# Last norm's weights loaded elsewhere, a later turn of the last activation, and a tail that sums most expert rows during the last pass

**Profiler page.** One profiled execution on the slowest core, in us unless ns is written; L12 is line 12 of the kernel. 1 busy time (PEld: TensorE's weight loads), 2 busy tenths in 40 slices (PEclk: granted clock), 3 DMA queues, 4 the chain that ended last, 5 costly groups with the idle time before them and its releaser, 6 DMA issues.

```text
span 1422.5 us, 19628 instructions
## 1 busy us (share of the span) xinstructions
PE 1294.6 (91%) x7086; PEld 1014.6 (71%) x7086; DVE 810.0 (57%) x1184; ACT 685.2 (48%) x976; POOL 95.7 (7%) x82
## 2 busy tenths in 40 slices
PE   5999977789999999999999967778999999999994
PEld 1678744458688888888879844476888888888883
DVE  2322586753533323233343485836988898898883
ACT  5422442552622212223244452536877787787772
POOL 2200000003011100111110000020000000000001
PEclk9999979799999999999999988899999999999997
DMA  9752246006133322233213426175999999999992
GB/s 366 267 185 100 79 148 238 0 20 262 60 100 104 123 74 72 96 104 123 80 48 112 151 97 248 41 302 195 390 350 350 397 367 349 367 390 358 355 365 104
DMA packets 96591, 282.25 MB, mean 198 GB/s; under 512 B 8704, under 2 KB 10256, under 8 KB 96272
## 3 DMA queue, kind: packets, MB, share of 16 engines
q1 hardware_dynamic: 90880, 264.27, 51.7%
q0 software_dynamic: 3344, 11.53, 2.1%
q10 hardware_dynamic: 2304, 5.58, 1.0%
HBM read 270.86 MB, written 10.49 MB: 198 GB/s over the span
## 4 chain that ended last, share of the span: by engine, by line
PE 77%; DVE 10%; ACT 4%; DMA 4%; issue 3%; SPq 1%; POOL 0%; ACTq 0%; DVEq 0%; POOLq 0%
PE ps L711 13%; PE ps L713 13%; PE ps L712 13%; PE ps L1128 5%; PE ps L1130 5%; PE ps L1129 5%; PE ps L1142 3%; PE ps L1144 3%; PE ps L1146 3%; PE ps L688 2%; DMA raw<-in_w_mod 2%; PE ps L804 2%; PE ps L806 2%; PE ps L805 2%; DMA raw<-in_w_gu 1%
## 5 line engine op out<-in xcount | busy, mean ns | idle before, releaser
L599 DVE TENSOR_TENSOR wlo<-raw,whi 128x1024 fp32r<-128x1024 f32 (+2 forms) x271 | 349.3, 1303 | 288.1 <-ACT whi L594 286.9
L594 ACT ACTIVATE whi<-raw 128x1024 fp32r<-128x1024 f32 (+2 forms) x271 | 298.2, 1107 | 221.5 <-PE ps L713 136.8
L711 PE MATMUL ps<-hhi,whi 128*128 128x512 f32 (+1 forms) x736 | 275.7, 375 | 5.5 <-DVE hlo L1757 3.8
L712 PE MATMUL ps<-hlo,whi 128*128 128x512 f32 (+1 forms) x736 | 272.3, 370 | 0.0
L713 PE MATMUL ps<-hhi,wlo 128*128 128x512 f32 (+1 forms) x736 | 272.2, 370 | 0.0
L711 PEld LDWEIGHTS ps<-hhi,whi 128*128 128x128 f32 x736 | 138.4, 188 | 43.1 <-issue 13.1
L713 PEld LDWEIGHTS ps<-hhi,wlo 128*128 128x128 f32 x736 | 138.4, 188 | 26.6
L712 PEld LDWEIGHTS ps<-hlo,whi 128*128 128x128 f32 x736 | 138.6, 188 | 25.6
L599 DVE TENSOR_TENSOR xlo<-raw,xhi 128x1024 fp32r<-128x1024 f32 (+1 forms) x98 | 132.0, 1354 | 33.6 <-ACT xhi L594 31.5
L594 ACT ACTIVATE xhi<-raw 128x1024 fp32r<-128x1024 f32 (+1 forms) x98 | 113.9, 1166 | 42.4 <-PE ps L1146 25.7
L1128 PE MATMUL ps<-whi,hs_hi 128*128 128x512 f32 (+1 forms) x256 | 95.4, 373 | 1.9 <-issue 1.9
(11 more groups left out here) (296 smaller groups left out, 2044.9 us busy)
## 6 DMA issues: line engine op xcount, KB each, us to landing
raw<-in_w_gu SPq DMA_DIRECT2D x230, 512.0 KB, 5.7
raw<-in_w_dn SPq DMA_DIRECT2D x80, 704.0 KB, 8.3
raw<-in_w_mod SPq DMA_DIRECT2D x52, 512.0 KB, 4.9
raw<-in_w_fm SPq DMA_DIRECT2D x32, 512.0 KB, 3.5
mraw<-in_w_mod SPq DMA_DIRECT2D x24, 512.0 KB, 6.5
raw<-in_w_out SPq DMA_DIRECT2D x16, 512.0 KB, 4.2
raw<-in_w_tg SPq DMA_DIRECT2D x8, 512.0 KB, 3.5
nraw<-in_w_mod SPq DMA_DIRECT2D x8, 512.0 KB, 7.4
```

The source lines that it names most:

```text
L594: nc.scalar.activation(high(v)[:, 0:cols], src[:, 0:cols], ACT.Copy).then_inc(hi_ready, 1)
L599: nc.vector.tensor_tensor(low(v)[:, 0:cols], landed_in(v)[0][:, 0:cols], high(v)[:, 0:cols].bitcast(F32), ALU.subtract).then_inc(lo_ready, 1)
L711: nc.tensor.matmul(outp, whs, xh, start=first, stop=False)
L712: nc.tensor.matmul(outp, whs, xl, start=False, stop=False)
```

**Old kernel.**

| what | value |
|---|---|
| median of 3 runs | 1427.2 us |
| the profiled execution | 1424.27 us, span 1422.5 us |
| TensorE matmul busy | 1294.6 us (91%) |
| VectorE busy | 810.0 us (57%) |
| ScalarE busy | 685.2 us (48%) |
| GpSimd busy | 95.7 us (7%) |
| mean granted clock of TensorE | 0.961 of full speed |
| DMA | 282.25 MB, mean 198 GB/s |

**Task.**

```python
# last layer
xl = xl + g1 * yl                                   # output projection of the mixers
hl = rmsnorm(xl, norm2_g[l]) * (1 + sc2) + sh2
# moe_swiglu(hl)
logits = (t @ router).astype(F32)
top_v, top_i = lax.top_k(logits, TOP_K)
gates = jax.nn.softmax(top_v, axis=-1)
combine = jnp.sum(jax.nn.one_hot(top_i, N_EXPERTS) * gates[..., None], axis=1)
for e in range(N_EXPERTS):
    y = y + combine[:, e:e + 1] * swiglu(t, w_gu[e], w_down[e])
xl = xl + g2 * y
return rmsnorm(xl, final_norm_g)
```

**Patch.** Four of the eight norm3u units go into space that the mixers' tiles have left, as soon as those are done, and the other four are issued after the first five expert units. In each pass the turn of the last activation group and the gather of the next tokens each come one down unit later. In the tail, the rows of all passes but the last are fetched during the last pass, scaled by their gates and added on GpSimd; TensorE turns these sums with the identity matrix and adds the last pass's rows straight from ys with a matrix of weights (wlast). The zero fill of y_rows covers one more pass. The last scaling is one operation in place of two.

```diff
             if unit in norm3u:
                 e = norm3u.index(unit)
-                return traw[:, e, :], landed2[e % LU], EARLY_USES[e % LU] + 2 + e // LU
+                place_of = (traw0, traw1, traw, traw)[e // 2]
+                return place_of[:, e % 2 + (2 if e >= NU - 2 else 0), :], *((c_in, LU + 1) if e >= LU else
+                                                                              (landed2[e], EARLY_USES[e] + 2))
...
-            sp.wait_ge(split_used, V_OUT[1] + 1)
-            for unit in norm3u:
+            sp.wait_ge(yT_done, 2 * GT)
+            for unit in norm3u[:LU]:
                 dst, arrived, _count = mod_landed(unit[1], unit[2])
                 sp.dma_start(dst, source(unit)[0]).then_inc(arrived, 16)
...
                 elif r == R:
+                    sp.wait_ge(split_used, V_OUT[1] + 1)
+                    sp.wait_ge(mod_used, NORM3[1] + 1)
+                    for unit in norm3u[LU:]:
+                        dst, arrived, _count = mod_landed(unit[1], unit[2])
+                        sp.dma_start(dst, source(unit)[0]).then_inc(arrived, 16)
                     sp.wait_ge(htm_done, 2)
...
-            def rows_back():
-
-                pe.wait_ge(diag_ready, 4)
+            def rows_back(n_pass):
+
+                pe.wait_ge(hs_ready, n_pass + 1)
+                pe.wait_ge(diag_ready, 1)
+                for t in range(2):
+                    mm = nc.tensor.transpose(ps[:, 6, t * P:(t + 1) * P], wpair[:, t, :], ident[:, :])
+                mm.then_inc(sum_done, 1)
                 mod_turns(MODT // 2)
                 for t in range(2):
-                    pe.wait_ge(back_in[t], 32)
+                    pe.wait_ge(at_ready, 1 + 3 * (t + 1))
                     for k in range(KT):
-                        for w in range(2):
-                            mm = nc.tensor.matmul(
-                                ps[:, k // 2, (k % 2) * LAT + t * P:(k % 2) * LAT + (t + 1) * P],
-                                back[:, t, w, k * P:(k + 1) * P], wdiag[:, t, w, :], start=(w == 0), stop=(w == 1))
-                        if k % 2 and t:
-                            mm.then_inc(sum_done, 1)
+                        nc.tensor.matmul(ps[:, k // 2, (k % 2) * LAT + t * P:(k % 2) * LAT + (t + 1) * P],
+                                         back(t, 0)[:, k * P:(k + 1) * P], ident[:, :],
+                                         start=(t == 0 and k % 2 == 0), stop=False, skip_group_check=True)
+                pe.wait_ge(diag_ready, 2)
+                pe.wait_ge(ys_ready, n_pass)
+                for k in range(KT):
+                    mm = nc.tensor.matmul(ps[:, k // 2, (k % 2) * LAT:(k % 2 + 1) * LAT], ys[:, k * P:(k + 1) * P],
+                                          wlast[:, :], start=False, stop=True, skip_group_check=True)
+                    if k % 2:
+                        mm.then_inc(sum_done, 1)
...
                 for n in NORM3[2:]:
                     mod_pair(n)
-                pe.wait_ge(modrow_out, MODT // 2)
...
+                    pe.wait_ge(modrow_out, MODT // 2)
                     for u in range(KT):
...
-                        if u == 0:
+                        if u == 1:
                             turn_act(i, FG - 1)
-                        if u == 1:
+                        if u == 2:
                             gather(i + 1)
...
             experts()
+            act.wait_ge(sum_done, 1)
+            nc.scalar.activation(wlast[:, :], ps[:, 6, 0:LAT], ACT.Copy).then_inc(diag_ready, 1)
...
                 pool.wait_ge(at_ready, 1)
-                pool.wait_ge(diag_ready, 1)
                 pool.wait_ge(ys_used, n_stored)
                 for t in range(2):
                     for w in range(2):
-                        nc.gpsimd.indirect_dma_start(back[:, t, w, :], None, y_rows[:, :],
+                        nc.gpsimd.indirect_dma_start(back(t, w), None, y_rows[:, :],
                                                      bass.IndirectOffsetOnAxis(slot_at[:, t, w:w + 1], 0)
                                                      ).then_inc(back_in[t], 16)
+                fetch(n_pass)
+                for t in range(2):
+                    pool.wait_ge(back_in[t], 32)
+                    for w in range(2):
+                        nc.gpsimd.tensor_scalar(back(t, w), back(t, w), last_f[:, 3, t, w:w + 1], None, ALU.mult
+                                                ).then_inc(at_ready, 1)
+                    pool.wait_ge(at_ready, 3 * (t + 1))
+                    nc.gpsimd.tensor_tensor(back(t, 0), back(t, 0), back(t, 1), ALU.add).then_inc(at_ready, 1)
...
-            nc.gpsimd.dma_start(y_rows[NE * P:2 * NE * P, :].rearrange("(p a) n -> p a n", p=P),
-                                back[:, 0, 0:1, :].broadcast_to([P, NE, D])).then_inc(y_zeroed, 16)
+            nc.gpsimd.dma_start(y_rows[(NE - 1) * P:2 * NE * P, :].rearrange("(p a) n -> p a n", p=P),
+                                zrow[:, 0:1, :].broadcast_to([P, NE + 1, D])).then_inc(y_zeroed, 16)
...
+            def last_weights():
+
+                f, g = slot_f, last_f
+                then(V.tensor_tensor(g[:, 2, :, :], gate2[:, :, 2:4], g[:, 0, :, :], ALU.mult))
+                then(V.tensor_reduce(last_s[:, 0, :], g[:, 2, :, :], AX.X, ALU.add))
+                then(V.tensor_scalar(f[:, 1, :, :], f[:, 3, :, :], count[:, 3:4], None, ALU.subtract))
+                then(V.tensor_tensor(f[:, 1, :, :], f[:, 1, :, :], g[:, 0, :, :], ALU.mult))
+                then(V.tensor_reduce(last_s[:, 1, :], f[:, 1, :, :], AX.X, ALU.add))
                 for t in range(2):
-                    for w in range(2):
-                        V.tensor_scalar(wdiag[:, t, w, :], ident[:, :], gate2[:, t, 2 + w:3 + w], None, ALU.mult
-                                        ).then_inc(diag_ready, 1)
+                    ins = V.tensor_scalar(wpair[:, t, :], slots[:, :], last_s[:, 1, t:t + 1], last_s[:, 0, t:t + 1],
+                                          ALU.is_equal, ALU.mult)
+                ins.then_inc(diag_ready, 1)
...
-                then(V.tensor_tensor(xn[:, k % 2, CTX:T], xT[:, k, CTX:T], rs[:, CTX:T], ALU.mult))
-                V.tensor_scalar(outT[:, k, :], xn[:, k % 2, CTX:T], final_g[:, k:k + 1], None,
-                                ALU.mult).then_inc(out_ready, 1)
+                V.scalar_tensor_tensor(outT[:, k, :], xT[:, k, CTX:T], final_g[:, k:k + 1], rs[:, CTX:T],
+                                       ALU.mult, ALU.mult).then_inc(out_ready, 1)
```

More of the change, by code:

```diff
@@ L131, in build @@
         raw2 = sb("raw2", [P, RE - R, DUNIT], F32, region)
+        back1 = sb("back1", [P, D], F32, region)
         region.close()
@@ L156, in build @@
         part = ExitStack()
-        traw = sb("traw", [P, NU, UNIT], F32, part)
+        zrow = sb("zrow", [P, 1, D], F32, part)
         part.close()
@@ L160, in build @@
         hs_lo = sb("hs_lo", [P, KT, P], F32R, region)
-        xg = sb("xg", [P, D], F32, region)
         esg = sb("esg", [P, 2, 2 * P], F32, region)
         eact = sb("eact", [P, 2, 2 * P], F32, region)
+        part = ExitStack()
+        traw = sb("traw", [P, NU // 2, UNIT], F32, part)
+        part.close()
         ehi = sb("ehi", [P, FJ, P], F32R, region)
@@ L166, in build @@
         ys = sb("ys", [P, D], F32, region)
-        wdiag = sb("wdiag", [P, 2, 2, P], F32, region)
+        xg = sb("xg", [P, D], F32, region)
+        wpair = sb("wpair", [P, 2, P], F32, region)
+        wlast = sb("wlast", [P, LAT], F32, region)
         pair_in = sb("pair_in", [P, 2, P], F32, region)
@@ L172, in build @@
         slot_f = sb("slot_f", [P, 4, 2, 2], F32, region)
+        last_f = sb("last_f", [P, 4, 2, 2], F32, region)
+        last_s = sb("last_s", [P, 2, 2], F32, region)
         slots = sb("slots", [P, P], F32, region)
@@ L180, in build @@
         passes = sb("passes", [P, 4], I32, region)
-        part = ExitStack()
-        back = sb("back", [P, 2, 2, D], F32, part)
-        part.close()
         xhi = sb("xhi", [P, HE - H, DUNIT], F32R, region)
@@ L187, in build @@
         region = ExitStack()
+        part = ExitStack()
+        traw0 = sb("traw0", [P, 2, UNIT], F32, part)
+        part.close()
         la = sb("la", [CH, T], F32, region)
@@ L193, in build @@
         s_b = sb("s_b", [P, 2, T], F32, region)
+        part = ExitStack()
+        traw1 = sb("traw1", [P, 2, UNIT], F32, part)
+        part.close()
         s_c = sb("s_c", [P, 2, T], F32, region)
@@ L399, in build @@
         EARLY_USES = [len(early[r::R]) for r in range(R)]
-        USES_2 = [n + 1 + NU // LU for n in EARLY_USES[:LU]] + [EARLY_USES[R - 1] + NU]
+        USES_2 = [n + 2 for n in EARLY_USES[:LU]] + [EARLY_USES[R - 1] + NU]
         assert LU == R - 1
@@ L573, in _, with back @@
             sp.wait_ge(stored, 16 * KT)
+        def back(t, w):
+            if t == 0:
+                return htm[:, w, :]
+            return hf[:, :, :].rearrange("p a n -> p (a n)") if w else back1[:, :]
```

(62 more changed lines are left out.)

**Estimate beforehand.** TensorE was taken to bound the expert passes, waits around it the three changed places; 9.5 + 4 + 7 + 1.5 - 1 = 21 us off 1427.2 gave 1406 us, range 1398 to 1415.

**After the run.** New time over old: 0.9838, so faster.

The changed kernel takes 1404.22 us (median of 4 runs, 1397.59 to 1407.76) against 1427.41 us (1421.28 to 1430.36) for the kernel before, on the same chip: ratio 0.9838, 95% interval 0.9809 to 0.9868, or 23.2 us less by the medians. The profiled execution has a span of 1405.8 us against 1422.5 us, which is only 16.7 us less.

The account below looks back on a forecast made before the run.

Parts of the forecast that it names:

- The loads: Start of the expert stage: loading four norm units early and four behind the first five expert units takes 9.5 us off.
- The later turn: Inside the eight passes: TensorE's 5.5 us of waits for eact go one unit of matmuls later; 4 us taken.
- the discount from 5.5 to 4 us: Inside the eight passes: of 5.5 us waited for eact only 4 us counted, as VectorE is nearly as busy.
- The tail: After the last pass: first addition near 1399, 7 us earlier; fused output operation saves 1.5 us more.
- The identity sums: Tail, after modulation's second turn: a quarter of the pieces, 16 matmuls of 128 columns, two pieces each, 4.7 us.
- GpSimd's and VectorE's added work: New small VectorE operations and GpSimd's six long ones cost perhaps 1 us.

**Why the prediction was right, and which of its terms were off.**

The total was right: 1406 us were forecast in a range of 1398 to 1415, and 1404.22 us were measured, 23.2 us less than the 1427.41 us of the kernel before (ratio 0.9838). The main cause is that the 4 MB of the last norm's weights no longer stand ahead of the first expert unit: the change loses 10.0 us between the first addition of the output projection and the first product of the passes (54.9 to 44.9 us), and that order of loads alone, put into the kernel before, took 9.7 us off the same stretch and gave a ratio of 0.9933. That the total came so near is in part luck, as two terms inside the passes were mis-sized in opposite directions (points 2 and 4).

1. *The loads, forecast 9.5 us.* The reasoning was that ScalarE waited 13.2 us for the first w_gu unit and, as it works in order, held the squares of the norm behind it. Right, in cause and size: in the changed kernel this wait is 1.5 us and TensorE's wait for the norm's sum 0.4 us in place of 11.3, and with only the old order of loads put back they were 14.1 and 12.1 us. (The forecast's own figures, 951.4 to 962.67 us less 1.5, give 9.8 us.) The gain is less than ScalarE's wait because the last output tile set a bound of its own: TensorE finished it at 951.4 us before, and the norm's sum began at 962.67.

2. *The later turn, forecast 4 us.* The mechanism held, the size was too small. TensorE's 0.7 us for eact in each pass are gone, TensorE is busy for 50.00 of 50 us inside the passes, and an ordinary pass went from 49.86 to 49.10 us: 5.3 us over the seven passes before the last, and 6.1 us for eight at this rate. The step that failed is the discount from 5.5 to 4 us for VectorE being "nearly as busy": VectorE was busy for 43.75 of 50 us before, 44.48 after, and no new wait for it showed in an ordinary pass. With the turn and the gather alone put back into the changed kernel the time was 9.0 us longer, since an ordinary pass then takes 50.05 us and the last pass and the tail lengthen by 2.1 and 1.2 us.

3. *The tail, forecast 7 + 1.5 us.* Right. The first of the last additions came 10.1 us after the last store of ys in place of 17.1 us, 7.0 us earlier, and the stretch from there to the end shrank from 16.6 to 14.7 us. Nearly all of these 1.9 us lie in the last scaling and its stores, which took 6.5 us in place of 8.3. The identity sums took 5.2 us for the 4.7 forecast. (The forecast calls them a quarter of the pieces, but they are 32 of 64, a half, and its 4.7 us are half of the 9.45 us that the 64 took.) The wait for the fetched rows (four gathers whose first began at 1392.66 us, TensorE at 1399.05 us) is gone; what now comes last before the sums is the second turn of modulation, for which TensorE waits 3.9 us.

4. *GpSimd's and VectorE's added work, forecast at 1 us.* This step failed too: the term was some 3.3 us. Beside GpSimd's six operations of 128x1024 TensorE waited 2.6 us for eact behind VectorE's slower splits, and the last pass took 52.6 us against 49.1 us for the others. With nearly all of this scaling left out the last pass took 49.3 us, 3.3 us less. (What the new small VectorE operations cost was not measured by itself.) One by one, eleven splits ran in these 22 us. Five took what they take elsewhere, 1.21 to 1.22 us for 1024 columns and 1.61 us for 1408, and six took 0.6 to 2.2 us more, 7.4 us together: one split beside each GpSimd operation. Two neighbours, the second beside GpSimd's first addition (start us, us):

```profile
1348.47 1.21 DVE L622 TENSOR_TENSOR wlo<-raw,whi 128x1024 fp32r<-128x1024 f32 x1
1354.52 3.42 DVE L622 TENSOR_TENSOR wlo<-raw,whi 128x1024 fp32r<-128x1024 f32 x1
```

A second profile of the changed kernel shows the same eleven durations within 0.02 us. It works the other way round as well. In the kernel with the scaling cut to one column, five of GpSimd's six short operations began during a split, and each ended 0.04 to 0.16 us after that split did; the one that had no split beside it took 0.28 us. Two of them, and the splits beside them:

```profile
1346.73 1.23 DVE L622 TENSOR_TENSOR xlo<-raw,xhi 128x1024 fp32r<-128x1024 f32 x1 [0.18 <-ACT xhi L617]
1346.78 1.22 POOL L1692 TENSOR_TENSOR htm<-htm 128x1 f32<-128x1 f32 x1
1351.42 1.63 DVE L622 TENSOR_TENSOR wlo<-raw,whi 128x1408 fp32r<-128x1408 f32 x1 [0.38 <-ACT whi L617]
1351.52 1.57 POOL L1692 TENSOR_TENSOR back<-back,hf 128x1 f32<-128x1 f32 x1
```

So GpSimd was held until the split was done, and VectorE's splits were either held or untouched, where a sharing of bandwidth would have slowed all eleven a little. The Trainium skill, page "SBUF — State Buffer", section "Who interferes with whom", says that a VectorE instruction with two SBUF inputs contends with a GpSimd instruction that reads SBUF. The trace agrees: splits, with both inputs in SBUF, were held, and the low part of the activation, with one input in PSUM, stayed at 0.41 us (0.42 without the scaling). The page also calls the sharing an exclusive lock in which the loser is fully blocked. The trace agrees here too, by the held and unheld operations above, though it does not show which of the two came first each time: the first held split began 0.24 us before its GpSimd operation by the profile. How long a GpSimd operation of 128x1024 holds VectorE is read from the splits (0.6 to 2.2 us) and not from its own span of 2.9 to 5.3 us, since such spans are rough and hold its own waits.

The errors of points 2 and 4 have opposite signs and nearly cancel: 5.3 us came off the first seven passes and 2.7 us went into the last (49.9 to 52.6 us), so that the passes gained 2.5 us (400.4 to 397.9 us) where 4 - 1 = 3 were forecast. With the three stretches at 10.0, 2.5 and 8.9 us the traces account for 21.4 of the 23.2 us; the rest is within the scatter of single runs, whose stages ahead of the change start the output projection anywhere from 929 to 938 us. The new tail by itself, without the two other parts, gave a ratio of 0.9985 (0.9965 to 1.0005): of the 7.9 us that its own stretch gained, 2.7 us were lost again in the last pass and some 1.4 us in the seven others (0.2 us each, cause open), and the 2.4 us by which the median moved are not told from the 3.8 us that are left.

**What to carry to other kernels.**

Look for loads that stand in one queue ahead of the unit that an in-order engine will wait for, and price them by the wait that they leave on the critical path, bounded by what else would end there; here that price came out within 0.5 us. When a wait of TensorE repeats in every pass and the engine it waits for still has time free (here VectorE was busy for 43.75 of 50 us), there is no ground to discount the wait. Elementwise work moved to GpSimd beside a VectorE that is nearly full is not free, even when it ends well ahead of its use, here 16 us ahead: take its price from the VectorE operations next to it, one by one and shape by shape, since a mean over all hides that some are held and others are not.

**What the runs showed that was not expected.**

- GpSimd's operations of 128x1024 took between 2.85 and 5.27 us each by the profile, 22.1 us for the six together (from 1346.3 to 1368.5 us), while the eleven splits beside them took 7.4 us more than they take elsewhere. The timeline of GpSimd in the changed kernel:

```profile
1346.34 7.12 POOL L1689 TENSOR_SCALAR htm<-htm,last_f 128x1024 f32<-128x1024 f32 x2
1353.54 3.32 POOL L1692 TENSOR_TENSOR htm<-htm 128x1024 f32<-128x1024 f32 x1
1356.83 5.27 POOL L1689 TENSOR_SCALAR back<-back,last_f 128x1024 f32<-128x1024 f32 x1
1362.08 2.85 POOL L1689 TENSOR_SCALAR hf<-hf,last_f 128x1024 f32<-128x1024 f32 x1
1365.01 3.46 POOL L1692 TENSOR_TENSOR back<-back,hf 128x1024 f32<-128x1024 f32 x1
```

- A wait can stay in the tail through a split that nothing uses: after the last pass VectorE's turn of modulation comes behind the split of one more unit, which waits for ScalarE, which first copies ys. TensorE idles 3.9 us for it in every profile of the new tail looked at.
- The granted clock differs between profiles of the same stage, and it accounts for much of what the stretches vary by. From the first addition to the first product the changed kernel took 44.9 and 44.2 us with a granted clock of 0.83 in the ten us before the first product, and the kernel with the turn put back, which has the same order of loads, took 42.8 us with 1.00 there. A wait also costs what comes after it: in the kernel before, TensorE idled for 11.3 us before the norm's sum, and the 4.3 us behind it (962.67 to 967 us) were granted 0.56.
- Unchanged stages ahead of the change differ by up to 9 us between profiles (929.3 to 938.2 us to the first addition). A difference of spans, 16.7 us here, is a poor measure of a change of this size; the stretches between fixed points repeat within about 1.5 us.
